# A hybrid decoder layer on eight cores: four-DMA shuffles, a new order inside the mixer's blocks, residual loads issued by SyncE, and w_up casts from block 2 on

## The chip, the cores and the metric

The kernel runs on all 8 cores of one Trainium2 chip, each with 2 of the 16 sequences, with no exchange between cores. The metric is device time in microseconds of the slowest core, from one launch.

## What is computed

One decoder layer over x (16 x 2048 x 1024) with 256 memory tokens for each sequence, cut to what matters:

```
h = rmsnorm(x, norm_mix_g); u = h @ w_in                 # 1536 columns
y_conv = swish(layernorm(causal_conv31(val * sigmoid(gate))))   # 512 channels
y_pool = ((mean over last 2/4/8/16 - token) @ pool_w[g]) * pool_scale
x = x + concat(y_conv, y_pool) @ w_out
h = rmsnorm(x, norm_xattn_g); x = x + cross_attention(h, rmsnorm(mem))
h = rmsnorm(x, norm_ffn_g)
x = x + (silu(conv3(h @ w_up)[gate]) * conv3(h @ w_up)[val]) @ w_down
out = rmsnorm(x, norm_final_g)
```

## The kernel before

A core works through three stages: the **mixer** (about 0 to 420 us), a junction that folds the memory into two matrices for each sequence and finishes the last mixer blocks, the **cross-attention** over 32 tiles of 128 rows (about 549 to 790 us), and the **FFN** (to the end). The order of every engine's instructions is written out by hand, one Python function for each engine (`tensor`, `scalar`, `vector`, `gpsimd`, `sync`), and engines meet at semaphores only. An engine runs its list in order, so an instruction that waits holds back all behind it.

The mixer runs over 8 blocks of 512 positions (`for it in range(NB)` in each engine's list). For block `it` TensorE does the input projection (`stage1`: 4 pairs of gate and value products, then 4 pooling products, each followed by the transposes of one 128-row tile of block it + 1), the convolution of block it - 1 (`conv`, 144 small matmuls against a table `convw`), the output projection of block it - 2 (`wout`), the layer-norm statistics of block it - 1 (`stat`) and the pooling projection of block it - 1 (`poolproj`). The transposes need tiles that ScalarE has scaled (`normed`, L493), for which VectorE computes an inverse root (`root`, twelve short dependent instructions, L693 to L704) from the sums of squares that ScalarE makes (`squares`, L482). A product goes to one of six PSUM banks (pmb) in turn; `bank` waits until the bank's last content was read.

What else the steps below touch:

- The x tiles of a block (`xin`, four of 512 KB) are loaded by ScalarE's DMA queue (`load_next`, L571), each after the tile before it in the same buffer was scaled. The same queue loads the residual tiles (`load_xr`, L581), which `wout_add` (L803, VectorE) needs; each waits for the store of the block before from the same buffer.
- SyncE's queue moves the gated values into the layout of the convolution (`shuffle_z`, L1140, 16 DMAs of 32 partitions) and the normalised convolution output back (`shuffle_y`, L1149, 16 DMAs), and stores the mixer's result (L1215).
- GpSimd builds half of `convw` (L1089) and VectorE the other half (`table`, L728), GpSimd makes the window sums (`tree`, L984 on) and issues the DMAs that cast: w_in in six pieces (L1060), w_out (L1105), w_up to a bf16 copy in HBM (`cast_wup`, L1057, one piece after each tree group from block 1 on, 22 in all) and, in the attention stage, w_down in 11 pieces (L1121).
- ScalarE makes swish (`silu`, L527) from what VectorE normalised (`lnstat`, `lnapply`, L773 to L787).

## Time and profile before

| | |
|---|---|
| median of 3 runs | 1727.2 us (1727.0 to 1733.49) |
| profiled execution, span of the slowest core | 1721.8 us |
| spans of the eight cores | 1690.0 to 1721.8 us |
| TensorE busy on the slowest core | 1606.7 us (93%) |
| VectorE, ScalarE, GpSimd busy | 1196.9, 834.2, 549.7 us |
| HBM read, written | 239.77, 59.77 MB |

The profiled execution is told by its span alone, 1721.8 us from the first to the last instruction of core 3; the median of the runs is 5.4 us longer, which is taken as what lies around the span. Below, a row of a timeline gives start and duration in us, engine, line, operation, tiles and shapes, and in brackets how long the engine was idle ahead of it and what released it. A row of a table of windows gives the stretch and its length, then the busy time of PE, PEld, DVE, ACT and POOL, TensorE's granted clock (1.00 is 2.4 GHz, 0.5 is 1.2 GHz), the DMA engines' busy share and GB/s. PE, DVE, ACT, POOL and SP are TensorE, VectorE, ScalarE, GpSimd and SyncE; ACTq and SPq are the DMA issues of the last two.

### The profile page before, as it was taken

The page shows a single profiled execution, that of the slowest core. Times are in us where ns is not written, and L with a number is a line of the kernel's source. Part 1 is how long each engine was busy: PE and PEld are TensorE (multiplying, and loading weights), DVE is VectorE, ACT ScalarE, POOL GpSimd, SP SyncE. Part 2 cuts the span into 40 slices and gives each one's busy share as a digit, 9 for nine tenths or more (in the row PEclk, how much of TensorE's full clock was granted, in tenths as well). Part 3 has the DMA queues.
Part 4 walks back from the last instruction along what each step waited for, and adds up shares of the span by engine and source line. Part 5 has one row for each costly group of instructions (what it writes and reads, how often), then busy time and mean ns, then how long its engine had stood idle before and what let it go on. Part 6 is the DMA issues. An engine that isn't in the chain of part 4 may idle for free.

```text
span 1721.8 us, 30307 instructions; the slowest of 8 cores (1690.0 to 1721.8 us)
## 1 busy us (share of the span) xinstructions
PE 1606.7 (93%) x8528; PEld 769.7 (45%) x8528; DVE 1196.9 (70%) x2349; ACT 834.2 (48%) x1695; POOL 549.7 (32%) x804
## 2 busy tenths in 40 slices
PE   3679999999798999999999999999999999999997
PEld 1345544556343444444444444444444444444433
DVE  3465667676745767677977787778786877787754
ACT  2443555442446657666564454444544545544431
POOL 4666435556000000001433333333233333333320
PEclk9889999999899999999999999999999999999999
DMA  8558666768655889977554745655647456554411
GB/s 181 114 112 185 160 165 190 194 192 209 117 163 166 196 188 205 203 198 252 168 176 112 215 140 154 182 159 156 188 144 206 144 155 191 150 163 130 139 67 74
DMA packets 148197, 284.36 MB, mean 165 GB/s; under 512 B 79456, under 2 KB 89824, under 8 KB 147168
## 3 DMA queue, kind: packets, MB, share of 16 engines
q1 hardware_dynamic: 132288, 215.70, 42.3%
q0 software_dynamic: 5952, 31.07, 11.4%
q10 hardware_dynamic: 9792, 35.66, 6.9%
q8 instruction: 72, 1.18, 0.3%
q14 instruction: 93, 0.76, 0.2%
HBM read 239.77 MB, written 59.77 MB: 174 GB/s over the span
## 4 chain that ended last, share of the span: by engine, by line
PE 69%; DMA 14%; DVE 7%; issue 5%; ACT 3%; ACTq 1%; SPq 0%; DVEq 0%; POOLq 0%; POOL 0%
PE pmb L280 67%; DMA t<-x 8%; DMA x<-t 5%; DVE t L841 2%; PE pmb L327 1%; ACT t L493 1%; ACTq L581 1%; ACT t L527 1%; DVE t L702 1%; DVE t L700 0%; DVE t L803 0%; PE ptb L288 0%; DVE t L798 0%; DVE t L704 0%; PE ptb L399 0%
## 5 line engine op out<-in xcount | busy, mean ns | idle before, releaser
L280 PE MATMUL pmb<-t,t 128*128 128x512 bf16 x6816 | 1509.1, 383 | 41.7 <-DVE t L803 7.4
L280 PEld LDWEIGHTS pmb<-t,t 128*128 128x128 bf16 x6816 | 668.2, 99 | 854.0 <-issue 83.8
L841 DVE SCALAR_TENSOR_TENSOR t<-pmb,t,t 128x511 f32<-128x511 f32 x352 | 262.1, 745 | 102.6 <-POOL t L1046 81.3
L559 ACT ACTIVATE t<-pmb,t 128x512 f32<-128x512 f32 x352 | 274.8, 784 | 76.4 <-PE pmb L280 76.0
L1054 POOL TENSOR_TENSOR t<-t 128x512 bf16<-128x512 f32 x176 | 231.4, 1315 | 196.3 <-ACT t L565 145.7
L844 DVE SCALAR_TENSOR_TENSOR t<-pmb,t,t 128x510 f32<-128x510 f32 x352 | 263.5, 749 | 36.7
L482 ACT ACTIVATE t<-t 128x1024 bf16<-128x1024 f32 x132 | 139.4, 1056 | 228.3 <-DVE t L803 172.7
L1046 POOL TENSOR_TENSOR t<-t,t 128x2 f32<-128x2 f32 x264 | 68.4, 259 | 440.1 <-ACT t L559 381.6
L803 DVE TENSOR_TENSOR t<-pmb,t 128x512 f32<-128x512 f32 x192 | 128.5, 686 | 99.7 <-PE pmb L280 82.7
L565 ACT ACTIVATE t<-t 128x512 f32<-128x512 f32 x176 | 110.5, 628 | 71.6 <-DVE t L844 71.4
L558 ACT COPY t<-pmb 128x2 f32<-128x2 f32 x264 | 41.4, 157 | 172.4 <-PE pmb L280 172.2
L493 ACT ACTIVATE t<-t,t 128x1024 bf16<-128x1024 f32 x68 | 77.8, 1148 | 33.2 <-DVE t L704 24.3
L1121 POOL DMA_DIRECT2D t<-w_down x11 | 5.8, 529 | 246.5 <-DVE t L803 246.5
L327 PE MATMUL pmb<-t,t 128*128 128x128 bf16 x1152 | 66.9, 220 | 3.1 <-issue 2.8
L991 POOL TENSOR_TENSOR t<-t 128x396 f32<-128x396 f32 x32 | 33.0, 1030 | 112.4 <-ACT t L507 111.1
L724 DVE TENSOR_TENSOR t<-ptb,t 128x1024 bf16<-128x1024 bf16 x36 | 43.9, 1224 | 34.7 <-PE ptb L288 34.7
L327 PEld LDWEIGHTS pmb<-t,t 128*128 128x128 bf16 x1152 | 65.5, 98 | 4.1 <-issue 3.9
L288 PE MATMUL ptb<-t,t 128*128 128x128 bf16 x288 | 24.7, 237 | 45.0 <-ACT t L493 44.9
L702 DVE SCALAR_TENSOR_TENSOR t<-t,t 128x1 f32<-128x1 f32 (+2 forms) x210 | 48.5, 231 | 22.8 <-DVE t L700 0.9
L700 DVE TENSOR_TENSOR t<-t 128x1 f32<-128x1 f32 (+3 forms) x234 | 46.2, 197 | 24.6 <-DVE t L697 0.3
L520 ACT ACTIVATE t<-pmb,t 128x512 bf16<-128x512 f32 x32 | 19.9, 687 | 88.8 <-PE pmb L280 88.6
L765 DVE TENSOR_REDUCE t<-t 128x128 f32<-128x2048 f32 x16 | 58.7, 3676 | 1.3 <-DVE t L754 1.2
(84 smaller groups left out, 948.9 us busy)
## 6 DMA issues: line engine op xcount, KB each, us to landing
t<-wub SPq DMA_DIRECT2D x176, 512.0 KB, 4.2
t<-x SPq DMA_DIRECT2D x92, 512.0 KB, 5.6
t<-x ACTq DMA_DIRECT2D x64, 512.0 KB, 10.6
x<-t SPq DMA_DIRECT2D x60, 512.0 KB, 6.6
out<-t SPq DMA_DIRECT2D x32, 512.0 KB, 5.0
wub<-w_up POOLq DMA_DIRECT2D x22, 512.0 KB, 8.5
t<-w_down POOLq DMA_DIRECT2D x11, 512.0 KB, 8.3
t<-t SPq DMA_DIRECT2D x128, 34.0 KB, 7.6
```

What stands on the lines that cost most here:

```text
L280: ins = e.matmul(out, lhsT=l, rhs=r, start=(i == 0), stop=(i == n - 1))
L327: ins = e.matmul(bk[:, k * 128:(k + 1) * 128], lhsT=convw[:, ct, j * 4:(j + 1) * 4, :].rearrange("p q c -> p (q c)"), rhs=Z[:, b % 2, ct, ...
L482: e.activation(out=jk[:], in_=src, func=AF.Square, scale=1.0 / 32.0, accum_out=ssb[:, c:c + 1]).then_inc(*sq.ev((ph, t)))
L493: e.activation(out=hb[:, t % 2, :], in_=src, func=AF.Copy, scale=rstd[:, c:c + 1]).then_inc(*hn.ev((ph, t)))
L559: e.activation(out=aGV[n % NA][:, xi, :], in_=bk[:], func=AF.Identity, scale=vcol(V_FW + ch * 3 + 2), bias=vcol(V_FB + ch)).then_inc(*fa.e ...
L565: e.activation(out=aGV[n % NA][:, 0, :], in_=aGV[n % NA][:, 0, :], func=AF.Silu).then_inc(*fsi.ev((b, j)))
L702: e.scalar_tensor_tensor(out=t, in0=t, scalar=-0.5, in1=x, op0=ALU.mult, op1=ALU.mult).then_inc(*nr.ev((key, i, "xyy")))
L803: e.tensor_tensor(out=dst, in0=PB[key][:], in1=dst, op=ALU.add).then_inc(*done.ev(key[1:]))
L841: e.scalar_tensor_tensor(out=a[:, 1:512], in0=bk[:, 0:511], scalar=vcol(V_FW + ch * 3 + 1), in1=a[:, 1:512], op0=ALU.mult, op1=ALU.add).th ...
L844: e.scalar_tensor_tensor(out=a[:, 2:512], in0=bk[:, 0:510], scalar=vcol(V_FW + ch * 3 + 0), in1=a[:, 2:512], op0=ALU.mult, op1=ALU.add).th ...
L1046: e.tensor_tensor(out=a, in0=a, in1=hE[:, b % 2, xi, j, :], op=ALU.add).then_inc(*fed.ev((b, j, xi)))
L1054: e.tensor_tensor(out=actT[b % 2][:, j, :], in0=aGV[n % NA][:, 0, :], in1=aGV[n % NA][:, 1, :], op=ALU.mult).then_inc(*fgt.ev((b, j)))
```

## The change

It leaves what is computed as it is and moves work:

1. **Start.** The six w_in pieces are issued after the four first x tiles have landed, one by one, instead of at once. The four squares run before the first scaling, and the roots of the first block are taken in two pairs instead of one by one. The block-diagonal matrix `blk` is built by two VectorE instructions from the identity instead of five GpSimd ones.
2. **Shuffles.** Channels of the convolution are laid over the partitions as c * 4 + phase instead of phase * 32 + c; the table, its mask, the bias layout and the host's tap layout follow. Each shuffle then takes 4 DMAs of 128 rows instead of 16 of 32 rows.
3. **Order of the blocks.** In blocks 0 and 1 the squares of the next block stand between the tanh instructions, two by two; the table instructions of VectorE are spread over blocks 0 and 1, one for each channel group; the scaling of the next block's tiles starts after the third tanh; from block 2 on, the two `silu` halves come after the third tanh and after the second pooling copy; `lnapply` of block it - 2 stands between the gated products of block it instead of at the end of block it - 1; the statistics of block 0 move from the end of block 1 into the projection of block 2.
4. **Queues.** The residual loads go to SyncE's queue, ahead of `shuffle_y`. w_out is issued by GpSimd after the second tree group of block 0. The casts of w_up start in block 2, three for each block, and the last four stand ahead of the first four w_down pieces in the attention stage.

On ScalarE, in block 1 of the mixer, up to the first scaling (t_57 is scratch, t_62 the tanh output). Before:

```order
L482 ACTIVATE t_57,t_50<-t_64 128x1024 [waits s_d_xin0,s_sq]
L482 ACTIVATE t_57,t_50<-t_64 128x1024 [waits s_d_xin1,s_sq]
L482 ACTIVATE t_57,t_50<-t_64 128x1024 [waits s_d_xin2,s_sq]
L482 ACTIVATE t_57,t_50<-t_64 128x1024 [waits s_d_xin3,s_sq]
L500 ACTIVATE t_62<-pmb 128x512 [waits s_glu,s_m_gate] x4
```

Now:

```order
L506 ACTIVATE t_63<-pmb 128x512 [waits s_glu,s_m_gate]
L488 ACTIVATE t_58,t_51<-t_65 128x1024 [waits s_d_xin0,s_sq]
L488 ACTIVATE t_58,t_51<-t_65 128x1024 [waits s_d_xin1,s_sq]
L506 ACTIVATE t_63<-pmb 128x512 [waits s_glu,s_m_gate]
L488 ACTIVATE t_58,t_51<-t_65 128x1024 [waits s_d_xin2,s_sq]
L488 ACTIVATE t_58,t_51<-t_65 128x1024 [waits s_d_xin3,s_sq]
L506 ACTIVATE t_63<-pmb 128x512 [waits s_glu,s_m_gate]
```

The first tanh of the block no longer stands behind four squares that wait for loads (s_d_xin).

On TensorE, at the end of block 1 (the convolution of block 0) and the start of block 2. Before:

```order
L327 MATMUL pmb<-t_69,t_68 128x128 x144
L334 MATMUL pmb<-t_54,t_44 128x256
L280 MATMUL pmb<-t_76,t_49 128x512 x4
L280 MATMUL pmb<-t_61,t_60 128x512 x72
L288 MATMUL ptb<-t_43,t_56 128x128 x8
```

Now:

```order
L331 MATMUL pmb<-t_70,t_69 128x128 x144
L282 MATMUL pmb<-t_77,t_49 128x512 x4
L282 MATMUL pmb<-t_62,t_61 128x512 x32
L340 MATMUL pmb<-t_55,t_44 128x256
L282 MATMUL pmb<-t_62,t_61 128x512 x40
L290 MATMUL ptb<-t_43,t_57 128x128 x8
```

The statistics product (L334, now L340) moves behind 4 pooling and 32 projection matmuls.

On SyncE, in block 3 (t_69 and t_70 take the z shuffle, t_74 and t_75 the y shuffle, t_72 the residual). Before:

```order
L1149 DMA t_74<-t_75 32x512 [waits s_m_wout,s_yln]
L1149 DMA t_74<-t_75 32x512 x3
L1149 DMA t_74<-t_75 32x512 [waits s_yln]
L1149 DMA t_74<-t_75 32x512 x3
...
L1140 DMA t_69<-t_63 32x544 [waits s_glu,s_m_conv]
L1140 DMA t_69<-t_63 32x544 x15
L1215 DMA x<-t_71 128x1024 [waits s_xw] x4
```

Now:

```order
L1160 DMA t_72<-x 128x1024 [waits s_d_st0]
L1160 DMA t_72<-x 128x1024 [waits s_d_st1]
L1160 DMA t_72<-x 128x1024 [waits s_d_st2]
L1160 DMA t_72<-x 128x1024 [waits s_d_st3]
L1152 DMA t_75<-t_76 32x4x512 [waits s_m_wout,s_yln]
L1152 DMA t_75<-t_76 32x4x512 [waits s_yln] x3
L1144 DMA t_70<-t_64 128x1x544 [waits s_glu,s_m_conv]
L1144 DMA t_70<-t_64 128x1x544 x3
L1226 DMA x<-t_72 128x1024 [waits s_xw] x4
```

The four residual loads stand at the head of the block's list, each behind the store of the block before, and both shuffles are a quarter as many issues.

The diff, cut to its core:

```diff
...
                     mms(bk[:], [(w_in[:, 2 * c + 1, k, :], h[:, k, :]) for k in range(KD)]).then_inc(*m_val.ev((b, c)))
+                    if b == 2 and c == 1:
+                        stat(0)
...
-                    if g == 7 and it >= 1:
+                    if g == 7 and it >= 2:
                         stat(it - 1)
...
-            def squares(b):
-                for i in range(4):
+            def squares(b, lo=0, hi=4):
+                for i in range(lo, hi):
...
             for t in range(4):
                 e.wait_ge(*d_xin[t].at(("mix", t)))
                 square("mix", t, xin[:, t, :])
-                if t:
-                    normed("mix", t - 1, xin[:, t - 1, :])
-                    load_next(1, t - 1)
-            normed("mix", 3, xin[:, 3, :])
-            load_next(1, 3)
+            for t in range(4):
+                normed("mix", t, xin[:, t, :])
+                load_next(1, t)
...
             for it in range(NB):
-                if it:
+                if it >= 2:
                     squares(it + 1)
                 for c in range(4):
                     tanh(it, c)
-                    if it >= 2 and c in (1, 2):
-                        silu(it - 2, c - 1)
-                    if it == 0 and c == 2:
-                        squares(1)
+                    if it == 0 and c in (1, 2):
+                        squares(1, 2 * c - 2, 2 * c)
+                    if it == 1 and c in (0, 1):
+                        squares(2, 2 * c, 2 * c + 2)
+                    if it and it + 1 < NB and c >= 2:
+                        normed("mix", (it + 1) * 4 + c - 2, xin[:, c - 2, :])
+                        load_next(it + 2, c - 2)
+                    if it >= 2 and c == (3 if it == 2 else 2):
+                        silu(it - 2, 0)
                 for g in range(4):
-                    if it + 1 < NB:
+                    if it + 1 < NB and it == 0:
                         normed("mix", (it + 1) * 4 + g, xin[:, g, :])
                         load_next(it + 2, g)
                     upool(it, g)
-                if it >= 2:
-                    load_xr(it - 2)
+                    if it and it + 1 < NB and g < 2:
+                        normed("mix", (it + 1) * 4 + g + 2, xin[:, g + 2, :])
+                        load_next(it + 2, g + 2)
+                    if it >= 2 and g == 1:
+                        silu(it - 2, 1)
...
                     pscale(it - 1)
             normed("mem", 0, xin[:, 0, :])
             normed("mem", 1, xin[:, 1, :])
-            load_xr(NB - 2)
...
-                if h == 1:
-                    load_xr(NB - 1)
...
             def table(ct):
-                e.tensor_tensor(out=convw[:, ct], in0=mask.unsqueeze(1).to_broadcast([128, NJ * 4, 32]),
-                                in1=vcol(V_CW + ct * NJ * 4, NJ * 4).unsqueeze(2).to_broadcast([128, NJ * 4, 32]),
+                e.tensor_tensor(out=convw[:, ct], in0=mask.unsqueeze(1).unsqueeze(3).to_broadcast([128, NJ, 32, 4]),
...
+            root("mix", 0, 2)
+            root("mix", 2, 2)
+            e.wait_ge(*d_gain.at(0))
             for i in range(4):
-                root("mix", i, 1)
...
+                evict("mix", i, hT[:, 0, :, i * 128:(i + 1) * 128], V_GMIX)
...
                 for c in range(4):
                     glu_out(it, c)
-                    if it == 0:
-                        table(8 + 2 * c)
-                        table(9 + 2 * c)
-                    if c == (1 if it else 2):
+                    if it < 2:
+                        table(8 + 4 * it + c)
+                    if c == (2, 1, 1)[min(it, 2)] if it < 3 else c == 0:
                         if it + 1 < NB:
                             root("mix", (it + 1) * 4, 4)
                         else:
                             root("mem", 0, 4)
+                    if it == 2 and c == 1:
+                        lnstat(0, 0)
+                        lnstat(0, 1)
+                    if it >= 2 and c in (1, 2):
+                        lnapply(it - 2, c - 1)
...
-                    if it >= 1 and g == 7:
+                    if it >= 2 and g == 7:
                         lnstat(it - 1, 0)
...
-                if it >= 1:
+                if it >= 2:
                     lnstat(it - 1, 1)
-                    lnapply(it - 1, 0)
-                    lnapply(it - 1, 1)
+            lnapply(NB - 2, 0)
+            lnapply(NB - 2, 1)
...
-                    if b and (b - 1) * 4 + g < NFF:
-                        cast_wup((b - 1) * 4 + g)
+                    if b == 0 and g == 1:
+                        e.dma_start(out=w_out[:], in_=dw_out).then_inc(*d_wout.ev(0, 16))
+                    if b >= 2 and g:
+                        cast_wup((b - 2) * 3 + g - 1)
...
-            load_win(0)
...
-            load_win(1)
-            e.memset(blk[:], 0.0).then_inc(*cst.ev("blk0"))
...
-            e.tensor_tensor(out=mask, in0=identf[:, 0:32], in1=identf[:, 32:64], op=ALU.add).then_inc(*cst.ev("m0"))
+            e.tensor_tensor(out=mask, in0=idv[:, :, 0], in1=idv[:, :, 1], op=ALU.add).then_inc(*cst.ev("m0"))
...
-            for i in range(3, 6):
+            for i in range(6):
+                if i < 4:
+                    e.wait_ge(*d_xin[i].at(("mix", i)))
                 load_win(i)
...
-            e.wait_ge(*cwv.at("all"))
             e.wait_ge(*cwd.at("all"))
+            e.wait_ge(*cbk.at("all"))
             e.dma_start(out=poolw[:], in_=dpoolw).then_inc(*d_pw.ev(0, 16))
-            e.wait_ge(*m_val.at((0, 3)))
-            e.dma_start(out=w_out[:], in_=dw_out).then_inc(*d_wout.ev(0, 16))
...
                 e.wait_ge(*xo.at((2 * i + 2, 1)))
+                if i < 4:
+                    cast_wup(18 + i)
                 e.dma_start(out=wdn[:, 2 * i:2 * i + 2], in_=dw_down[:, 2 * i:2 * i + 2]).then_inc(*d_wdn.ev(0, 16))
...
-                for p in range(4):
-                    for q in range(4):
-                        e.dma_start(out=Z[p * 32:(p + 1) * 32, b % 2, q * 4:(q + 1) * 4, :].rearrange("c k m -> c (k m)"),
-                                    in_=glT[q * 32:(q + 1) * 32, p].rearrange("c k m -> c (k m)")).then_inc(*d_Z[b % 2].ev(b, 16))
+                for q in range(4):
+                    e.dma_start(out=Z[:, b % 2, q * 4:(q + 1) * 4, :].rearrange("c k m -> c (k m)"),
+                                in_=glT[q * 32:(q + 1) * 32].rearrange("c p k m -> c p (k m)")).then_inc(*d_Z[b % 2].ev(b, 16))
 
             def shuffle_y(b):
                 if b:
                     e.wait_ge(*m_wout.at((b - 1, 7)))
                 for q in range(4):
                     e.wait_ge(*yln.at((b, q)))
-                    for p in range(4):
-                        e.dma_start(out=yT[q * 32:(q + 1) * 32, p, :],
-                                    in_=ysl[p * 32:(p + 1) * 32, q * 4:(q + 1) * 4, :].rearrange("c k m -> c (k m)")).then_inc(*d_y.ev(b, 16))
+                    e.dma_start(out=yT[q * 32:(q + 1) * 32, 0:4, :],
+                                in_=ysl[:, q * 4:(q + 1) * 4, :].rearrange("c k m -> c (k m)")).then_inc(*d_y.ev(b, 16))
+
+            def load_xr(b):
+
+                for i in range(4):
+                    if b:
+                        e.wait_ge(*d_st[i].at((b - 1, i)))
+                    e.dma_start(out=xr[:, i, :], in_=mix_rows(dx, b, i)).then_inc(*d_xr[i].ev((b, i), 16))
...
             for it in range(NB + 2):
                 if it >= 2:
+                    load_xr(it - 2)
                     shuffle_y(it - 2)
                 if it < NB:
                     shuffle_z(it)
...
```

## Rows read from the trace of the kernel before

**Rows 1.** Spans and mean granted TensorE clock of the cores
```profile
core 3: 1721.8 us, clock 0.980
```

**Rows 2.** Waits of VectorE, core 3, 118 to 420 us: total, times, longest
```profile
DVE t L803 <- DMA t<-x: 17.0, 9, 3.8
```

**Rows 3.** Timeline of TensorE, core 3
```profile
32.40 18.57 PE L280 MATMUL pmb<-t,t 128*128 128x512 bf16 x72 [1.58 <-DVE t L724]
57.62 1.01 PE L288 MATMUL ptb<-t,t 128*128 128x128 bf16 x8 [6.65 <-ACT t L493]
...
68.53 10.52 PE L280 MATMUL pmb<-t,t 128*128 128x512 bf16 x48 [1.58 <-DVE t L724]
85.45 7.29 PE L280 MATMUL pmb<-t,t 128*128 128x512 bf16 x24 [6.40 <-ACT t L500]
...
117.22 1.19 PE L334 MATMUL pmb<-t,t 128*128 128x256 f32 x2 [8.34 <-DVE t L765]
...
208.47 12.25 PE L280 MATMUL pmb<-t,t 128*128 128x512 bf16 x56
...
375.78 20.88 PE L280 MATMUL pmb<-t,t 128*128 128x512 bf16 x96 [0.28 <-DVE t L778]
```

**Rows 4.** Windows of core 3: block 3 of the mixer
```profile
175.10:228.20 53.10, 48.46 (x342) 26.41 (x342) 33.44 (x54) 23.82 (x43) 26.44 (x30) 0.95 0.72 181
```

**Rows 5.** Timeline of TensorE, core 6: starts of blocks 3 and 7
```profile
167.89 15.70 PE L280 MATMUL pmb<-t,t 128*128 128x512 bf16 x71 [1.02 <-DVE t L778]
...
355.26 20.88 PE L280 MATMUL pmb<-t,t 128*128 128x512 bf16 x94 [0.28 <-DVE t L778]
```

**Rows 6.** DMA view, core 3, 0 to 60 us: GB/s in slices of 1.5 us
```profile
GB/s 0 2 168 268 283 269 185 206 216 251 218 180 191 172 169 191 186 202 197 240 240 249 199 194 172 180 134 22 0 0 5 0 5 0 0 0 0 0 23 98
```

**Rows 7.** Timeline of ScalarE, core 3
```profile
23.95 1.06 ACT L482 ACTIVATE t<-t 128x1024 bf16<-128x1024 f32 x1 [4.03 <-DMA t<-x]
...
81.47 1.06 ACT L482 ACTIVATE t<-t 128x1024 bf16<-128x1024 f32 x1 [12.00 <-DMA t<-x]
...
482.27 3.07 ACT L644 ACTIVATE t<-pmb,t 128x512 bf16<-128x512 f32 x5 [3.76 <-DMA x<-t]
```

**Rows 8.** Timeline of VectorE, core 3
```profile
25.20 0.15 DVE L693 TENSOR_SCALAR t<-t 128x1 f32<-128x1 f32 x1 [1.59 <-ACT t L482]
...
28.10 0.16 DVE L704 SCALAR_TENSOR_TENSOR t<-t,t 128x1 f32<-128x1 f32 x1
...
45.95 3.95 DVE L728 TENSOR_TENSOR t<-t,t 128x1152 bf16<-128x1152 f32 x2
...
175.43 0.23 DVE L695 TENSOR_SCALAR t<-t 128x128 int32<-128x128 int32 x1
...
420.95 1.09 DVE L695 TENSOR_SCALAR t<-t 128x128 int32<-128x128 int32 x1
```

**Rows 9.** Timeline of GpSimd, core 3: first and last instruction of block 2's tree
```profile
138.54 1.02 POOL L991 TENSOR_TENSOR t<-t 128x396 f32<-128x396 f32 x1 [14.95 <-ACT t L507]
...
167.31 0.25 POOL L1019 COPY t<-t 128x64 f32<-128x64 f32 x1
```

**Rows 10.** Timeline of SyncE, core 3: shuffles around block 3
```profile
184.27 9.79 SPq L1149 DMA_DIRECT2D t<-t  x16
194.22 19.24 SPq L1140 DMA_DIRECT2D t<-t  x16
```

**Rows 11.** DMA issues, core 3, 175 to 228 us: count, KB each, us to landing
```profile
t<-t SPq DMA_DIRECT2D x16, 32.0 KB, 2.0
```

**Rows 12.** The page's DMA queues, core 3: packets, MB, share of 16 engines
```profile
q0 software_dynamic: 5952, 31.07, 11.4%
```

**Rows 13.** Waits of TensorE in the attention stage: core 3, then core 1
```profile
PE pmb L280 <- ACT t L539: 4.8, 6, 1.3
PE ptb L399 <- DVE t L824: 3.1, 10, 0.9
...
PE ptb L399 <- DVE t L824: 1.4, 3, 0.9
```

51 lines of the change are left out of this document (23 added, 28 removed).

## The prediction

> **What bounds the kernel now.** I read the spans of the cores first: core 3 is the slowest, 1721.8 us [rows 1], and the median of the runs, 1727.2, is 5.4 us more; I take that difference as fixed. The change touches the mixer, the four loads at the junction and the start of the attention stage, so the FFN is left alone. TensorE does the work that ends last in nearly every stretch, so I went through its timeline for the places where it stands still in the mixer. There are four kinds [rows 3]. It waits for the first scaled tile of block 1 (6.65 us), for the first tanh of block 1 (6.40 us), for the statistics of block 0 (8.34 us), and from block 2 on in small pieces for the output banks, because VectorE's residual additions wait for the residual loads: 17.0 us in nine waits [rows 2]. Core 6 does blocks 3 to 6 with hardly such waits: from 167.89 to 355.26 us, 46.84 us a block [rows 5]; core 3 takes from about 175.1 to 375.78 [rows 3, 4]. These four are what the change can take away. A difference under 0.5% (8.6 us) could not be told from no change here.
>
> **Start and block 0.** Today the last tile of the first block is squared at 23.95 us [rows 7], although x and the vectors are only 2.53 MB. In the slices of 4.5 to 9 us, with w_in not yet moving, the core reads 268 to 283 GB/s; from 9 us on, about 200 for both streams [rows 6]. Up to 9 us that is 1.49 MB; the other 1.04 MB at 270 GB/s takes 3.9 us, so with w_in behind x the last tile lands at about 12.9 us. From the start of the last square to the first projection matmul (root, scaling, transposes, eviction) takes 8.45 us today (23.95 to 32.40) [rows 3, 7]; I add 1.6 us, an estimate, because two tiles instead of one are then still to be scaled: about 23.0 instead of 32.4. w_in's first piece then has some 10 us to land.
>
> The block then runs into its second limit. The bytes until the start of block 1 are the same and the DMA engines move them without a break until about 40.5 us [rows 6], so the last x tile of block 1 may land only then. Square, root (12 instructions, 25.20 to 28.26 us, so 3.1 us [rows 8]) and scaling put its first transposes at about 46 instead of 57.62 us; today the root stands behind pairs of table instructions, one pair 3.95 us [rows 8], and the change leaves one table between two products. From there to the first product of block 1 I leave the 10.9 us of today (57.62 to 68.53): **-11.6 us**. Ends: -7 (no gain at the start, since all engines' transfers may share the same limit, and only the tables gone) and -16 (x of block 1 lands as early as TensorE wants it).
>
> **Block 1** (68.5 to 118.4 us). The tanh no longer stands behind squares that wait 12.00 us for a load [rows 7]: -6.4. The product on the statistics moves into block 2: -8.3. After the first wait 24 matmuls take 7.29 us, where 48 took 10.52 ahead of it: 2.0 us more than at that pace [rows 3], as the granted clock sinks where TensorE stood still (0.95 over block 3 [rows 4]). Against that: GpSimd no longer waits for VectorE's tables, so its tree of block 0 starts earlier and runs beside the root of block 2's tiles. A short VectorE operation beside a tree took 1.09 us where it takes 0.23 alone [rows 8]; I take 3 us, between 0 and 0.86 us for each of the twelve operations of the root, 10 us. **-13.7 us**, ends -17 and -6.
>
> The Trainium skill (SBUF — State Buffer, Who interferes with whom) says that a VectorE instruction with two SBUF inputs contends with a GpSimd instruction that reads SBUF, and that whoever issues first blocks the other for the whole instruction. By that rule every one of the twelve could be held, the gain of block 1 would be 6 us and the sum 7 us longer, 1698; I find the long form in a few operations only, and the sum stays at 3 us.
>
> **Block 2.** VectorE does more here: after the second product it has root, statistics and the first half of the normalisation ahead of the third product, so its evictions of block 3's tiles start late and TensorE waits for the third transposes; I put this at 5 to 8 us, an estimate: a root of 3.1 us [rows 8] and the statistics and half a normalisation as further short operations. It loses the residual waits of this block. **-2 us**, ends -9 and +5.
>
> **Blocks 3 to 6.** The residual loads leave the queue in which they stand behind the x loads and go to the head of SyncE's list for the block, where they wait only for the stores of the block before; the output projection that needs them starts 33 us into block 3 [rows 3, 4]. Blocks 3 to 6 should approach core 6's 187.4 us from 200.6: -13.2, of which I take **-11**, since core 3's loads are slower than core 6's. Ends -13 and -4. The DMA engines are busy 0.72 of the time in block 3 [rows 4], so there is room for loads that start early.
>
> The shuffles cost nothing where they shrink: SyncE spends 19.24 us on 16 z issues [rows 10], but z is used only a block later, so the cover is a whole block. y is the tight one: today its issues end at 194.06, it lands 2.0 us after each [rows 10, 11], and the output projection starts at 208.47 [rows 3], 12 us of cover; the second silu half now comes about 7 us later in the block, so 5 us are left. Costed at nothing; if the cover is gone, see the rivals. Tables in the new layout have the same 1152 elements: nothing. GpSimd's tree (138.54 to 167.56, 29 us [rows 9]) fits a block of 47.
>
> **Junction.** ScalarE's wait of 3.76 us for a store, so that it can issue residual loads between evictions, is gone [rows 7]; TensorE waited for those evictions: **-2.5**, ends 0 and -4.
>
> **Attention.** Four casts more on GpSimd's queue. That queue took 11.4% of the span for 31.07 MB [rows 12], 6.3 us a MB, so four of 0.52 MB are 13 us of DMA time. Core 3 already stood 7.9 us in waits that go back to late loads there, core 1 almost none [rows 13]. I take **+5**, ends 0 and +13.
>
> Sum: -11.6 - 13.7 - 2 - 11 - 2.5 + 5 = -35.8; 1721.8 - 35.8 + 5.4 = **1691.4 us**.
>
> **Rivals.**
> (a) The mixer is bound by the DMA engines, not by who issues when. The gain at the start and that of blocks 3 to 6 then fail: only the tables (-7), block 1 (-13.7) and the junction stay, and attention costs its 5: -18, 1709. For it: the transfers fill the engines up to 40 us [rows 6] and eight cores load at once. Against: 0.72 busy is not full [rows 4], and core 6 moves the same bytes at 46.84 us a block [rows 5]. The Trainium skill (DMA: Bandwidth & Descriptors, Issuing engines are not separate DMA queues) stands on this side: DMAs from all engines run on the same 16 and interleave, so several issuers only save issue time.
> (b) The attention stage pays the full 13 us for the casts on the slowest core, and block 2 its +5: -21, 1706. For it: the stage's loads are already late on core 3. Against: core 1 with the same w_down pieces is not late [rows 13].
> (c) All terms near their good ends, which add up to -59: at -55, 1672. For it: core 6 shows blocks without waits. Against: every term must hit at once.
> (d) Slower: y becomes the wait. The output projection of all six blocks 2 to 7 waits for a shuffle that is issued about 7 us later than now. If a y shuffle of 128 rows lands L us after the last silu, each block loses L - 7; above L of 13 us the six blocks eat the 35.8. At L = 16: 54 us lost, 1745. For it: y has lost most of its cover, and a shuffle of 128 rows has no row in this trace. Against: 32 KB land in 2.0 us [rows 11].
> (e) The new shuffles or loads change no issue order that matters, and only block 1 gains: -14, 1713; little speaks for it, since the instruction lists do move.
>
> **Chances.** Forecast 0.52, (a) 0.14, (b) 0.13, (c) 0.12, (d) 0.05, (e) 0.04. Faster by over 0.5% is below 1718.6: forecast, (b), (c), most of (a) and half of (e), 0.90; within 0.5%: the rest of (a) and (e), 0.05; slower: (d), 0.05. The range of 8 in 10 takes the forecast with its bounds and (a), (b) and the nearer half of (c): 1665 to 1713 us.
>
> **What would show it.** Right: the first dense matmul before 25 us and block 1's first product before 60; no wait for ScalarE's tanh or for the statistics in block 1; VectorE's residual additions without a DMA wait; blocks 3 to 6 within 47 to 49 us each on the slowest core. Wrong: TensorE waiting for the output projection's y, long waits in block 2, a slower core by DMA waits in attention, or blocks still over 50 us with the residuals in time.

## The result, and the profile after

The changed kernel takes 1710.6 us in the median (1710.1 to 1716.7) against 1727.2 before: ratio 0.9903, 95% interval 0.9876 to 0.9930, a gain of 16.6 us. The forecast was 1691.4, a gain of 35.8. The direction was right and the time lies inside the range, but less than half of the forecast gain came. Executions in which a whole die ran at a lower clock, several per cent longer, are left out of every time and mean here.

The spans of the cores in the profiled execution show first where to look (core: span, mean granted clock):

```profile
core 0: 1703.3 us, clock 0.985
...
core 3: 1692.8 us, clock 0.986
...
core 6: 1715.2 us, clock 0.982
```

Core 3, on which the sum was made, went from 1721.8 to 1692.8 us [rows 1]: -29.0. But core 6, at 1690.1 us the fastest but one before, is now the slowest, 25.1 us longer. In the mean of the eight cores the span went from 1705.3 to 1703.4 us only.

This compares one execution of each kernel, and the cores change places between executions: in the four of the changed kernel the slowest was core 6, 5, 7 and 6, and the profiled one took 1716.7 us, the other three 1710.1 to 1710.7. So core 3 and core 6 stand for a slow and a fast core of before, not for places on the chip. Set beside the eleven executions of the kernel before that belong to e13 to e16, measured apart, the mean over these four shows the same shape: the slowest core falls from 1722.8 to 1710.5 us, the mean of the cores from 1708.6 to 1701.2, the fastest core from 1693.5 to 1690.6.

TensorE's timeline on core 3 answers to [rows 3] (start, duration, engine, line, operation, tiles; in brackets the idle time ahead and what released it):

```profile
26.17 18.64 PE L282 MATMUL pmb<-t,t 128*128 128x512 bf16 x72 [1.58 <-DVE t L726]
46.29 0.61 PE L290 MATMUL ptb<-t,t 128*128 128x128 bf16 x8 [1.47 <-ACT t L499]
...
55.00 15.70 PE L282 MATMUL pmb<-t,t 128*128 128x512 bf16 x72 [1.58 <-DVE t L726]
...
81.56 1.01 PE L290 MATMUL ptb<-t,t 128*128 128x128 bf16 x8 [5.12 <-ACT t L499]
...
94.80 7.93 PE L282 MATMUL pmb<-t,t 128*128 128x512 bf16 x36
103.62 0.67 PE L340 MATMUL pmb<-t,t 128*128 128x256 f32 x2 [0.89 <-DVE t L767]
...
123.63 1.01 PE L290 MATMUL ptb<-t,t 128*128 128x128 bf16 x8 [6.36 <-DVE t L726]
...
151.89 15.70 PE L282 MATMUL pmb<-t,t 128*128 128x512 bf16 x72 [0.28 <-DVE t L780]
...
171.27 0.61 PE L290 MATMUL ptb<-t,t 128*128 128x128 bf16 x8 [1.51 <-ACT t L499]
...
343.81 20.88 PE L282 MATMUL pmb<-t,t 128*128 128x512 bf16 x96 [0.28 <-DVE t L780]
...
376.51 13.93 PE L282 MATMUL pmb<-t,t 128*128 128x512 bf16 x56 [3.73 <-DMA t<-t]
...
431.64 42.63 PE L282 MATMUL pmb<-t,t 128*128 128x512 bf16 x196 [1.82 <-DMA t<-t]
477.31 19.00 PE L282 MATMUL pmb<-t,t 128*128 128x512 bf16 x86 [3.03 <-DMA t<-t]
...
518.63 0.61 PE L405 MATMUL ptb<-t,t 128*128 128x128 bf16 x8 [3.60 <-DVE t L826]
```

The waits named in the forecast for the mixer are gone or small: the first dense matmul starts at 26.17 instead of 32.40 us, block 1 at 55.00 instead of 68.53, the statistics wait 0.89 instead of 8.34 us, and none of VectorE's residual additions waits for a load any more. Block 3 starts at 151.89 instead of 175.14, block 7 at 343.81 instead of 375.78, the attention stage's first transposes at 518.63 instead of 549.2. Other waits are new: 5.12 us in block 1 for ScalarE's scaling of the third tile, 6.36 us in block 2 for VectorE's evictions, 1.5 us in each of blocks 3 to 6 for ScalarE's scaling of the second tile, and three waits for y, 3.73 us in block 7, 1.82 and 3.03 us in the junction.

On core 6 the attention stage is where the time went. These are its waits from 515 to 785 us (engine, line, what it waited for: total, times, longest), and the lines of the DMA view of 500 to 800 us that hold GpSimd's queue:

```profile
ACT t L488 <- DMA t<-x: 27.7, 12, 7.1
...
ACT t L499 <- DMA t<-t: 17.1, 5, 6.7
PE pmb L282 <- ACT t L545: 12.4, 4, 4.8
```

```profile
q0 software_dynamic: 1712, 7.87, 18.0%
...
t<-w_down POOLq DMA_DIRECT2D x11, 512.0 KB, 9.0
...
wub<-w_up POOLq DMA_DIRECT2D x4, 512.0 KB, 11.8
```

Before, on the same core and in the same stage, ScalarE waited 11.9 us for x tiles and 4.0 us for the transposing DMAs, TensorE 3.3 us for the exponentials, and GpSimd's queue took 13.6%. Read as a chain: the loads land late, so ScalarE's squares and scalings are late, so its exponentials are, and TensorE waits for the bank that they read. The last link is the one that counts: in the mean of the cores TensorE waits 11.4 us for the exponentials, 2.1 before, while ScalarE's own waits for x can be as long at little cost (31.5 us on core 6 in e1 below, with a stage of 236.0 us).

Some of these waits cost a second time, in the clock. On core 6 TensorE stands idle for 20.7 of the stage's 257.9 us (7.9 of 232.4 before), about half of the difference; the rest is the same products at a lower granted clock, 0.96 in the stage against 1.00. Ahead of the longest wait 16 products take 3.62 us, behind it 6.40, at a granted clock of 0.55 (623.21 to 629.45 us):

```profile
614.76 3.62 PE L282 MATMUL pmb<-t,t 128*128 128x512 bf16 x16
623.21 6.40 PE L282 MATMUL pmb<-t,t 128*128 128x512 bf16 x16 [4.83 <-ACT t L545]
```

### The profile page after: what moved, and what is told of

The parts are those of the page before. It is cut to its first block, busy times and chain, and to the rows that moved or that the text cites. A ratio compares the mean times of both kernels' runs of the same rounds, so it can differ in the third digit from the quotient of the medians.

```text
span 1715.2 us, 30065 instructions; the slowest of 8 cores (1692.8 to 1715.2 us)
## 1 busy us (share of the span) xinstructions
PE 1605.7 (94%) x8528; PEld 770.4 (45%) x8528; DVE 1195.8 (70%) x2327; ACT 832.5 (49%) x1695; POOL 551.0 (32%) x799
## 3 DMA queue, kind: packets, MB, share of 16 engines
q1 hardware_dynamic: 133824, 232.46, 46.9%
## 4 chain that ended last, share of the span: by engine, by line
PE 71%; DMA 11%; DVE 7%; issue 5%; ACT 3%; POOL 2%; SPq 1%; DVEq 0%; ACTq 0%; POOLq 0%
PE pmb L282 67%; DMA x<-t 6%; DMA t<-x 3%; PE pmb L331 3%; DMA t<-t 2%; DVE t L843 1%; ACT t L533 1%; PE ptb L290 1%; ACT t L499 1%; DVE t L800 1%; DVE t L704 1%; DVE t L702 1%; PE ptb L405 0%; DVE t L786 0%; ACT t L488 0%
## 5 line engine op out<-in xcount | busy, mean ns | idle before, releaser
L488 ACT ACTIVATE t<-t 128x1024 bf16<-128x1024 f32 x132 | 139.4, 1056 | 215.3 <-DVE t L805 175.3
L533 ACT ACTIVATE t<-t,t 128x128 bf16<-128x128 f32 x128 | 50.8, 480 | 33.6 <-DVE t L789 31.1
L702 DVE TENSOR_TENSOR t<-t 128x1 f32<-128x1 f32 (+3 forms) x228 | 46.6, 204 | 24.9 <-DVE t L706 1.1
L726 DVE TENSOR_TENSOR t<-ptb,t 128x1024 bf16<-128x1024 bf16 x36 | 43.6, 1222 | 26.0 <-PE ptb L290 25.4
L1068 POOL DMA_DIRECT2D wub<-w_up x22 | 12.2, 556 | 153.1 <-DVE t L805 153.1
```

The lines of the kernel that those rows point to most:

```text
L488: e.activation(out=jk[:], in_=src, func=AF.Square, scale=1.0 / 32.0, accum_out=ssb[:, c:c + 1]).then_inc(*sq.ev((ph, t)))
L533: ins = e.activation(out=ysl[:, ct, :], in_=hc[:, ct, :], func=AF.Silu, scale=vcol(V_LNG + ct), bias=vcol(V_LNB + ct))
```

## The experiments

Every run has the kernel before beside it on the same chip; e1 to e4, e5 to e8, e9 to e12 and e13 to e16 are four groups on four chips. The ratio is to the kernel before, with its 95% interval. The next columns are means over the eight cores of the profiled execution, in us, from TensorE's timelines: a block (a third of the way from the convolution in block 3 to that in block 6), the first transposes of the attention stage, the stage's length from the first to the last transposes, the span. The last column is the mean span of the cores over all executions.

Ratios of different groups are not to be set side by side: beside the four groups the kernel before took 1738.3, 1737.3, 1737.0 and 1724.8 us, in the first three with pairs of its cores at a lower granted clock (last section). The changed kernel, measured twice, has 1701.2 and 1701.6 us in the last column, so that column is the better one across groups.

| kernel | ratio | block | stage from | stage | span | span, all |
|---|---|---|---|---|---|---|
| before | 1 | 48.7 | 537.6 | 233.0 | 1705.3 | by group 1713.3, 1717.9, 1715.2, 1708.6 |
| changed | 0.9903 (0.9876 to 0.9930) | 48.0 | 519.1 | 247.6 | 1703.4 | 1701.2 |
| e1 | 0.9807 (0.9773 to 0.9841) | 50.3 | 523.7 | 233.8 | 1693.9 | 1691.0 |
| e2 | 1.0043 (1.0011 to 1.0075) | 48.5 | 538.4 | 246.0 | 1719.3 | 1721.7 |
| e3 | 0.9850 (0.9811 to 0.9889) | 46.5 | 509.6 | 250.4 | 1696.2 | 1696.5 |
| e4 | 1.0237 (1.0200 to 1.0273) | 54.8 | 568.1 | 248.4 | 1752.0 | 1758.7 |
| e5 | 0.9851 (0.9816 to 0.9887) | 48.0 | 517.7 | 245.5 | 1699.8 | 1700.3 |
| e6 | 0.9981 (0.9954 to 1.0008) | 51.0 | 534.4 | 246.5 | 1717.9 | 1718.4 |
| e7 | 0.9909 (0.9873 to 0.9945) | 48.7 | 521.5 | 231.6 | 1709.4 | 1707.5 |
| e8 | 0.9890 (0.9828 to 0.9951) | 48.0 | 513.4 | 246.2 | 1695.7 | 1700.5 |
| e9, changed again | 0.9879 (0.9843 to 0.9914) | 48.0 | 519.5 | 247.2 | 1702.9 | 1701.6 |
| e10 | 0.9893 (0.9862 to 0.9924) | 48.0 | 537.1 | 230.8 | 1704.5 | 1705.7 |
| e11 | 0.9864 (0.9829 to 0.9899) | 46.9 | 532.3 | 233.2 | 1703.3 | 1699.8 |
| e12 | 0.9849 (0.9814 to 0.9884) | 46.9 | 532.2 | 232.6 | 1702.7 | 1698.1 |
| e13 | 0.9867 (0.9841 to 0.9892) | 48.0 | 526.2 | 230.0 | 1692.6 | 1691.8 |
| e14 | 0.9832 (0.9801 to 0.9864) | 46.6 | 520.0 | 232.7 | 1688.7 | 1687.7 |
| e15 | 0.9845 (0.9811 to 0.9880) | 48.8 | 517.6 | 232.9 | 1686.9 | 1685.9 |
| e16 | 0.9944 (0.9920 to 0.9969) | 48.3 | 534.0 | 233.1 | 1704.5 | 1704.5 |

My theory after the result was that the four late casts of w_up cost the attention stage some 14 us. The rival was that the stage is longer because all cores now enter it together (513 to 523 us; before 523 to 550).

**e1: the changed kernel, all casts in the mixer.**

```diff
-                    if b >= 2 and g:
-                        cast_wup((b - 2) * 3 + g - 1)
+                    if b >= 2 and (b - 2) * 4 + g < NFF:
+                        cast_wup((b - 2) * 4 + g)
...
-                if i < 4:
-                    cast_wup(18 + i)
```

> The changed kernel with all 22 w_up casts in the mixer, four for each block from block 2, none in the attention stage. From the first to the last transposes of the probabilities the attention stage takes 233 us before and 248 us after the change (mean of the eight cores). Theory A, the four late casts hold up the loads and the transposing DMAs of that stage: it goes back to 231 to 236 us, and if the mixer has room for one more cast in a block (blocks 3 to 6 stay at 48 us) the time is 1694 to 1700 us. Theory B, all eight cores now enter the stage within 8 us of each other (before: 27 us) and contend for memory: the stage stays at 245 to 250 us and the time at 1708 to 1712. Mixed case: the mixer pays for the casts, blocks of 49 us or more, time 1700 to 1706.

The stage fell to 233.8 us. The mixer paid: 50.3 us a block, and the stage starts 4.6 us later than in the changed kernel. The mixed case: the time is 1702.7 us, inside the 1700 to 1706 that it gave.

**e2: the kernel before, last four casts in the attention stage.**

```diff
-                    if b and (b - 1) * 4 + g < NFF:
+                    if b and (b - 1) * 4 + g < 18:
...
+                if i < 4:
+                    cast_wup(18 + i)
```

> The kernel before, of which only the last four w_up casts are moved ahead of the first four w_down pieces in the attention stage; the cores still enter that stage 27 us apart. Theory A (the casts cost the stage): stage 245 to 250 us in the mean of the cores instead of 233, time 1735 to 1742. Theory B (entering together costs it): stage 233 us, time 1724 to 1728.

The stage takes 246.0 us although the cores enter it 31 us apart (524.7 to 555.5). With e1 this settles the first question: the casts in the stage, not the entering together, make it 13 to 14 us longer. The time rose by 0.43%, 7 us, less than the stage did.

**e3: first silu half after the fourth tanh.**

```diff
-                    if it >= 2 and c == (3 if it == 2 else 2):
+                    if it >= 2 and c == 3:
```

> The changed kernel with the first silu half of blocks 3 to 7 after the fourth tanh instead of the third. Theory: in blocks 3 to 6 the fourth tanh and the scaling of the second tile stand behind the silu, which waits for VectorE's normalisation, and TensorE waits 1.5 us for that tile; then that wait goes, the blocks take 46.5 us instead of 48.0, and the time falls by 5 to 6 us to about 1705. Rival: the y shuffle has no cover left, the output projection waits for it instead, blocks stay at 48 us or get longer, time 1710 or more.

Blocks of 46.5 us on all cores, and the 1.5 us wait is gone. The stage starts 9.5 us earlier than in the changed kernel and is 2.8 us longer. The theory holds for the blocks; the mean span over all executions is 5 us lower, but the time, 1709.3 us, can't be told from the changed kernel's.

**e4: residual loads by ScalarE again, at the places of before.** The function `load_xr` and its calls go back to ScalarE's list.

> The changed kernel with the residual loads issued by ScalarE again, at the places of before. The prediction's reason: the residual loads wait behind the x loads, VectorE's additions wait for them (17 us on core 3 before), and the uneven cores come back: blocks 3 to 6 take 48 us on some cores and 50 us or more on others, the junction is 2 to 4 us longer, time 1718 to 1724. Rival: what made the cores uneven was the 32-piece shuffles and the cast in each tree group, not the queue of the residuals: no waits for residuals, blocks of 48 us on all cores, time 1709 to 1714.

Far worse than both theories: 1.0237. No residual addition waits for a load. What waits is TensorE, for y (core 4, 120 to 430 us), and in the junction ScalarE's silu of block 6 stands behind residual loads that wait for a store (410 to 580 us):

```profile
PE pmb L282 <- DMA t<-t: 26.6, 6, 6.9
```

```profile
PE ptb L290 <- ACT t L499: 31.5, 1, 31.5
ACT t L533 <- DMA x<-t: 29.4, 1, 29.4
```

In the new order the second silu half comes late, so y is shuffled late, and ScalarE now issues four residual loads of 512 KB while that half runs: in the mixer y lands 5.5 us after its issue in the median on core 4, 3.0 in the changed kernel. In the new order the move of the residuals is a condition, whatever it gains by itself (e16).

**e5: w_in as soon as the mask is built.** The wait for each x tile ahead of a w_in piece is left out.

> The changed kernel with all six w_in pieces issued as soon as GpSimd has built its mask (about 3.5 us), not behind the four x tiles. The prediction's reason: w_in takes half of the bandwidth, the last x tile lands 7 us later or more, and the first dense matmul comes at 31 to 33 us instead of 26; block 1 then starts up to 6 us later and the time rises by 3 to 6 us, to 1714 to 1717. Rival: w_in and x arrive together anyway and the later w_in only moves the wait to the first products: first dense matmul within 2 us of 26, no change of time.

The first dense matmul starts at 28.41 us on core 6 (26.00 in the changed kernel) and at 32.65 on core 7. The convolution in block 1 starts at 89.8 us in the mean of the cores (85.1 in the changed kernel, 98.7 before). So the order of w_in gives 4.7 of the 13.6 us gained up to there, and the time does not show it: 0.9851, and 1700.3 us in the last column.

**e6: sixteen DMAs a shuffle again, a quarter of the rows each.**

```diff
-                    e.dma_start(out=yT[q * 32:(q + 1) * 32, 0:4, :],
+                    for r in range(4):
+                        e.dma_start(out=yT[q * 32 + r * 8:q * 32 + r * 8 + 8, 0:4, :],
...
```

> The changed kernel with each shuffle cut into 16 DMAs again (a quarter of the rows each, same layout, same bytes). The prediction costed the number of issues at nothing: time within 3 us of 1710.6. Rival, from the run with residual loads on ScalarE's queue, in which the output projection waited 26.6 us for y: SyncE's list is now what y waits for, 16 issues take 10 to 19 us in it, the output projection waits 2 us or more in each of blocks 2 to 7 and the time rises by 10 us or more.

The rival. TensorE waits on core 3 (120 to 520 us) for y, since SyncE issues y, then z, with 15 and 21 us for each:

```profile
PE pmb L282 <- DMA t<-t: 25.2, 7, 10.4
```

```profile
325.14 15.41 SPq L1154 DMA_DIRECT2D t<-t  x16
340.70 21.14 SPq L1145 DMA_DIRECT2D t<-t  x16
```

Blocks take 51.0 us and the gain is gone (0.9981).

**e7: w_down in the FFN's first block, casts as in the changed kernel.**

```diff
-                e.dma_start(out=wdn[:, 2 * i:2 * i + 2], in_=dw_down[:, 2 * i:2 * i + 2]).then_inc(*d_wdn.ev(0, 16))
...
+                    if b == 0 and 1 <= j <= NFF // 2:
+                        e.dma_start(out=wdn[:, 2 * j - 2:2 * j], in_=dw_down[:, 2 * j - 2:2 * j]).then_inc(*d_wdn.ev(0, 16))
```

> The changed kernel with the 11 w_down pieces moved out of the attention stage into the first block of the FFN; the four late casts stay where they are. Theory A1, the attention stage is over-full with traffic of GpSimd's queue, of whatever kind: without 5.8 MB of w_down it falls from 248 to 229 to 234 us in the mean of the cores (31 tiles of 7.35 us are 228), the FFN stays at 935 to 938 us, time 1692 to 1697. Theory A2, it is the casts themselves (each reads and writes): the stage stays at 240 us or more and the time at 1704 or more.

The stage fell to 231.6 us with the casts in place, so it is the traffic of the queue, of either kind. But the FFN took 956.4 us instead of 936.8, and the time is not the theory's: the cost moved on (TensorE, core 0, 740 to 1710 us, waiting for w_up's copies).

```profile
PE pmb L282 <- DMA t<-wub: 22.0, 2, 13.7
```

**e8: blocks 1 and 2.** In block 1 the scaling of tiles 3 and 4 goes ahead of the pooling copies; in block 2 the second `lnapply` goes behind two evictions.

> The changed kernel with two waits of its first blocks taken away: in block 1 the scaling of the third and fourth tile stands ahead of the pooling copies, which wait for GpSimd's tree of block 0, and in block 2 the second half of the normalisation stands behind two of VectorE's evictions. Theory: TensorE's waits for the third transposes of block 1 (5.1 us) and block 2 (6.4 us) were the whole loss there; they fall to below 1 and to about 4 us, and every later block starts 7 to 10 us earlier. Because the slowest core is decided in the attention stage, the time falls by 5 to 10 us, to 1701 to 1706. Rival: the wait moves on to the next instruction (pooling bank, or y in block 2) and block 3 starts less than 3 us earlier.

The rival: the convolution of block 3 starts 2.0 us earlier (173.3 against 175.3). In block 1 the wait went, in block 2 it passed from VectorE's eviction to ScalarE's scaling behind the silu (core 6):

```profile
119.95 1.01 PE L290 MATMUL ptb<-t,t 128*128 128x128 bf16 x8 [7.09 <-ACT t L499]
```

**e9: the changed kernel again**, as a control.

> The changed kernel unaltered, as the control for the other runs on this chip: ratio to the kernel before 0.985 to 0.993, attention stage 245 to 251 us in the mean of the cores, blocks 3 to 6 at 48.0 us.

**e10: the four casts right behind w_o, in the junction.**

```diff
             e.dma_start(out=wo[:], in_=dw_o).then_inc(*d_wo.ev(0, 16))
+            for i in range(4):
+                cast_wup(18 + i)
...
-                if i < 4:
-                    cast_wup(18 + i)
```

> The changed kernel with the four late casts issued right behind w_o in the junction, where the DMA engines then stand idle for some 15 us (475 to 490 us), and not in the attention stage. Theory A1 (the stage is over-full with GpSimd's queue): the attention stage falls to 231 to 236 us, the mixer keeps its 48.0 us a block, the junction does not get longer, time 12 to 16 us below the control. Rival: the casts delay what the junction waits for (y of block 7, the residuals, the transposing DMAs): junction 5 us longer or more, time 5 to 9 us below the control.

The stage fell to 230.8 us, and the junction took all of it back: it starts 17.6 us later. TensorE waits for y of block 7 (core 6), and the DMA view of 452 to 505 us says why: y lands 38.9 us after its issue, 19.7 in the control.

```profile
496.54 21.49 PE L282 MATMUL pmb<-t,t 128*128 128x512 bf16 x86 [20.18 <-DMA t<-t]
```

```profile
t<-w_o POOLq DMA_DIRECT2D x1, 2048.0 KB, 22.3
wub<-w_up POOLq DMA_DIRECT2D x4, 512.0 KB, 35.6
t<-x SPq DMA_DIRECT2D x1, 512.0 KB, 33.2
t<-t SPq DMA_DIRECT2D x4, 128.0 KB, 38.9
```

**e11: e10 and e3. e12: e11 and e8.**

> Casts after w_o, and the first silu half after the fourth tanh in blocks 3 to 7. If the two losses add (blocks 46.5 us, attention 231 to 236 us) the time is 18 to 24 us below the control, ratio to the kernel before 0.974 to 0.980. If one eats the other (shorter blocks leave the loads less time, the attention stage takes it back), 12 to 16 us below the control.

> As the run before it, and the two edits of blocks 1 and 2 together. By the run of those alone block 3 starts 2 us earlier, since block 2's wait moves from VectorE's eviction to ScalarE's scaling of the third tile: time 1 to 3 us below the run before it, at the limit of what can be told.

Neither is told apart from e10 or from the control by its time. In the profiled execution of both, one pair of cores was slower in blocks 2 and 3 without waiting for anything (last section); their other executions show no such pair, so it does not explain the times.

**e13: the casts once the first output projection of block 7 is done.**

```diff
+            e.wait_ge(*m_wout.at((NB - 1, 0)))
+            for i in range(4):
+                cast_wup(18 + i)
             e.wait_ge(*m_vw.at((1, 7, 1)))
...
-                if i < 4:
-                    cast_wup(18 + i)
```

> The changed kernel with the four late casts issued once the first output projection of block 7 is done (about 478 us), that is after y of block 7 has landed, into the stretch of 475 to 490 us in which the DMA engines stand idle. Theory 'collision' (casts cost only where a small transfer that TensorE waits for is in flight at the same time): the attention stage takes 230 to 235 us, the junction stays within 4 us of the control's 129 us, time 11 to 15 us below the control. Theory 'volume' (2 MB of casts cost 14 to 18 us wherever they stand outside the mixer): the junction grows or the stage stays long, time within 6 us of the control.

Between the two theories. The stage takes 230.0 us and starts 6.7 us later than the control's, since the transposing DMAs now meet the end of the casts (13.0 us to land on core 6, 5.5 in the control) and ScalarE's scaling and evictions wait behind them (TensorE, core 6, 390 to 530 us; the control has 2.9 us in this row):

```profile
PE pmb L282 <- ACT t L657: 9.6, 1, 9.6
```

The mean span is 10.3 us below the control, over all executions 9.8; blocks and FFN agree with the control's to 0.2 us. The ratio can't be told from the control's, whose kernel before was slower. So, by the spans, the casts' cost depends on what they meet, and some of it can be avoided.

**e14: e13 and e3.**

> The same, and the first silu half after the fourth tanh. If nothing new becomes the wait, blocks 3 to 6 take 46.5 us where the granted clock stays at 1.00, and the time is 5 to 8 us below the run before it; if the granted clock falls on one pair of cores, as in the two earlier runs with blocks of 46.5 us, the slowest core takes that back and the time is the same.

0.9832 against 0.9867, 0.35% or 6 us; the intervals overlap, but the mean span is 3.9 us lower too, over all executions 4.1. No pair of cores lost its clock in this profile.

**e15: all casts in the mixer, and e3.**

> All 22 casts in the mixer and the first silu half after the fourth tanh. If the DMA engines bound the blocks that carry four casts (49.0 us each in the run with casts alone), the silu gives nothing: blocks of 48.5 us or more, time within 3 us of that run. If the silu's wait was still in those blocks, 47 to 48 us and a time 5 to 8 us lower.

48.8 us a block, against 50.3 in e1 (48.0 in the changed kernel): the silu's 1.5 us comes off, and the rest of the casts' price stays. On the whole a time that can't be told from e14. e1, e14 and e15 keep the casts out of the attention stage and beat the kernel before clearly. Against the changed kernel's two measurements (0.9903, and e9) the interval of e1 overlaps with neither, that of e14 with one, that of e15 with both; the groups differ, so which of the three is best stays open. In the last column all three are 10 us or more below the changed kernel.

**e16: the kernel before, with only the residual loads moved to SyncE.**

> The kernel before, of which only the residual loads are moved to the head of SyncE's list for each block. The prediction's term: VectorE's 4 to 17 us of waits for residuals go on all cores, blocks 2 to 6 take 47 to 48 us on all of them, the time falls by 8 to 13 us. Rival, from the run with 16 DMAs in a shuffle: with 32 shuffle issues in SyncE's list the four loads ahead of them push y and z back, TensorE waits for y instead, and the time does not fall, or rises.

0.9944, a gain of 9.6 us, in the forecast's 8 to 13. VectorE's waits for residuals are gone on all eight cores; a block takes 47.0 to 51.5 us by core, not 47 to 48 on all. The rival's mechanism is there too: TensorE waits for y on every core, 1.2 to 11.0 us, core 4 the longest. Over all executions the slowest core falls from 1722.8 to 1713.6 us, the mean from 1708.6 to 1704.5, and the fastest rises from 1693.5 to 1695.6: the move evens the cores out.

## Why the prediction went wrong, by its steps

Of the 35.8 us forecast 19.2 did not come. Two steps share them about evenly: the attention term (9.5 us too small in the mean of the cores) and the terms up to the attention stage, which add up to 40.8 us and gave 30.6 on core 3 and 30 on the four slow cores.

**The attention term was mis-sized, the largest single miss.** The step: four casts are 13 us of DMA time, of which I take +5, "ends 0 and +13", because core 3 stood 7.9 us in late loads and core 1 almost none [rows 12, 13]. The volume was right, the discount was not. The stage became 14.5 us longer in the mean of the cores, -0.4 on core 3 and +25.4 on core 6; the end at +13 was below the mean. The sum priced the transfers alone; on core 6 about half of the loss is the clock that TensorE lost by waiting. e1, e2 and e7 show the cause from three sides: take the casts out, put them into the kernel before, or take other traffic of the same queue out. Rival (b), 1706 us, held this mechanism; its second half, +5 us in block 2, did not come (+0.3). That the time, 1710.6, lies beside rival (a)'s 1709 is chance, since the blocks rule (a) out.

**The sum was made on one core of one execution.** In that execution cores 1, 3, 5 and 7 reached the attention stage at 546 to 550 us, the other four at 523 to 532. By then the change had gained 30 us on the first four and 7 us on the others (core 6 1.8, the mean 18.5), and the stage's price falls on nearly all. What the slow cores gain counts only until the others are the slowest, and no term of the sum was about those. In the eleven executions of the kernel before that belong to e13 to e16, one of two neighbours (0 and 1, 2 and 3 and so on) is 20 us longer than the other in the mean, at least 6 us in every pair, and which one it is changes. With the residual loads moved (e16) it is 9 us, in the changed kernel 10. Why neighbours share these waits so unevenly was not examined.

The 5.4 us that the sum takes as fixed are not: in every execution with spans on record the time is 1.5 to 1.6 us above the longest span, so the sum started from an execution about 4 us faster than the median.

The other steps, on core 3, forecast and measured:

- Opening and block 0: -11.6 forecast, -13.5 measured (block 1 starts at 55.00). The split was off: the last x tile was squared at 15.93 us, not 12.9, so the first dense matmul came at 26.17 and missed the sign "before 25"; in the slices from which x's rate was taken w_in already moved 0.14 of 1.23 MB. The order of w_in gives 4.7 us by e5, not most of the gain.
- Block 1: -13.7, measured -10.1 (the products after its convolution start at 94.80 instead of 118.4). The waits for tanh and statistics went, but a 5.1 us wait for the third tile's scaling took the place of a part, because a pooling copy ahead of it waits for GpSimd's tree (e8 moves it, and the wait is gone). The 3 us for the root beside the tree were right: on core 6 it ran from 63.93 to 70.01 us, 6.1 instead of 3.1.
- Block 2: -2, measured +0.3; the wait of 5 to 8 us was forecast and is 6.36.
- Blocks 3 to 6: -11, measured -8.7: 48.0 us a block, where e3 shows 46.5 without the 1.5 us that the new place of the silu costs.
- Block 7, junction: -2.5, measured +1.4. ScalarE's wait for a store went, y's came (8.6 us in three waits; 4.2 to 10.5 on the eight cores).
- The shuffles: "cost nothing where they shrink" holds for the changed kernel and hides what they do. With 16 DMAs the new order loses 1% (e6); the cover of y, estimated at 5 us, is that thin. That rival (d) did not happen is owed to the four-DMA shuffles and the residuals' place (e4), not to room that y had.

Of the signs named as wrong three appeared: waits for y, a long wait in block 2, and cores slowed by DMA waits in the attention stage.

Rival (a), a mixer bound by the DMA engines, is out for the changed kernel, whose blocks take 48.0 us on every core with 0.7 to 0.9 of the engines busy. With all casts in the mixer TensorE waits for y in blocks 3 to 6 (e1, 2.3 to 9.7 us a core), at much the same share of busy engines; whether the engines are what bounds these blocks is not shown.

In the forecast one rule of the Trainium skill (SBUF — State Buffer, Who interferes with whom) could have held each of the twelve root operations beside GpSimd's tree, 10 us. The trace shows five long ones, among them these, the first of them with one SBUF input (VectorE, core 6; the others take 0.16 to 0.17 us):

```profile
63.93 1.01 DVE L695 TENSOR_SCALAR t<-t 128x4 f32<-128x4 f32 x1
...
66.87 1.28 DVE L704 SCALAR_TENSOR_TENSOR t<-t,t 128x4 f32<-128x4 f32 x1
...
68.52 0.80 DVE L702 TENSOR_TENSOR t<-t 128x4 f32<-128x4 f32 x1
```

The other rule of the Trainium skill (DMA: Bandwidth & Descriptors, Issuing engines are not separate DMA queues) says that DMAs of all engines share the same 16 and interleave. The trace agrees: y on SyncE's queue, behind four residual loads, lands 19.7 us after its issue beside w_o on GpSimd's (e9) and 38.9 us beside w_o and the casts (e10). That moving the residual loads pays all the same (e16) is a matter of what they stand behind in a list.

## What to carry to other kernels

Make the sum for the fastest core too when the metric is the slowest: what a change takes off the slow cores counts only down to where the others then stand. Look at several executions before a core is called the slow one. Price a transfer by the DMA time that it takes in the stage where it lands, in full where TensorE already waits for loads there, add what the clock may lose by the waits, and look for the stretch in which the engines stand idle and nothing small is in flight. Before two moves are costed apart, ask whether one makes the other's cover: here the new order stands only on the shorter shuffles and the moved residual loads.

## What the runs showed of the hardware that was not expected

**A casting DMA costs by what it reads.** In e13, core 0, 475 to 487 us, and in the changed kernel, core 6, 490 to 500 us, casts run alone in the first, plain loads with one transposing DMA in the second (queue: packets, MB, share of 16 engines):

```profile
q0 software_dynamic: 91, 1.74, 98.9%
```

```profile
q1 hardware_dynamic: 583, 2.15, 76.1%
```

The casts take 12 x 0.989 / 1.74 = 6.8 us of all 16 engines for a MB, the plain loads 10 x 0.761 / 2.15 = 3.5. But a cast is counted by the 512 KB of bf16 that it writes; it reads 1 MB of fp32 for that (`cast_wup`). For a MB read the two cost the same, 3.4 and 3.5 us, so a cast is to be priced by its source.

**A pair of cores can lose clock without a wait.** In e11, block 2, cores 4 and 5 were granted 0.81 in the mean, the other six cores 1.00; in e12 it was cores 2 and 3. TensorE stood still nowhere (busy columns and clock as in [rows 4], 128 to 184 us, core 3, then core 5):

```profile
128.00:184.00 56.00, 55.64 (x487) 34.46 (x485) 37.71 (x60) 27.74 (x49) 33.58 (x39) 1.00 0.80 191
```

```profile
128.00:184.00 56.00, 55.91 (x354) 30.36 (x352) 33.57 (x55) 25.07 (x46) 27.18 (x32) 0.81 0.65 168
```

It costs these cores about 14 us in the profiled executions. The blocks without the 1.5 us wait are not the condition: e3 and e14 have them and were granted 0.99 or more from 126 to 219 us on every core, and e7, which keeps the wait, had two such pairs. The kernel before has them most: in 32 of its 35 executions beside e1 to e12 the mean granted clock of one to three pairs of neighbours is 0.960 to 0.971, of all other cores 0.972 or more, and in none of its eleven on the chip of e13 to e16; in none of nine of the changed kernel. On that chip the kernel before takes 12 us less in the median; beside e1 to e4 its two executions without such a pair took 1723.9 and 1731.9 us, the median 1738.3. So the gain of a ratio holds for its chip, and part of the ratios of e1 to e12 is this clock. Why it comes is open; no run was made for it.
